# The seam between two segments of a hybrid decoder layer: T1 summed inside the recurrence, two weight quarters exchange homes, GpSimd's root first, the last rows of o in a place of their own

### What is the reference?

```python
h = rms_norm(x, norm_w) * (1 + scale) + shift           # SEQ 2048 x D_MODEL 1024
proj = h @ w_in
aq, ak, av, ag, rq, rf, ri, rg = split(proj)
attn = sliding_window_attention(aq, ak, av, sinks) * silu(ag)
f = lb + (1 - lb) * sigmoid(rf)
rec = hgrn2_chunkwise(rq, f, ri)                        # 8 heads, key and value width 128, chunks of 64
rec = rms_norm(rec, rec_norm_w) * silu(rg)
out = x + gate * (concatenate([attn, rec]) @ w_out)
```

### Which lines change?

It concerns the seam alone (unit `n` = 3, which is `GU`), but for one line on GpSimd.

- For unit 3, B12 and B22 exchange homes (`quarter`, `SEAM_HOME`). B12 is loaded at step 13 into `g_raw3`, B22 after the last `rmix_ok` into `g_raw1`. The two loads of unit 4 exchange places in the SP queue accordingly.
- T1 is summed on VectorE at step 16, ahead of `a_T`'s masked copy.
- On ScalarE the first three `copy_p1` stand ahead of `mix_copy` of quad 14 and of the squares of quad 15; `weights_hi(3, 2)` stands ahead of S1's high part; the last `mix_copy` behind it.
- On VectorE the last `r_mix` (now `mix_rows`) stands behind A22's modulation and S1's sum, and `weights_lo(3, 2)` ahead of S1's low part.
- The last rows go to `o_last`, so S1's high part no longer waits for the last store.
- On SP, B21 is issued between A21 and A22 instead of behind both; it still waits for `kout_ok`, and A22 now stands behind that wait.
- GpSimd at step 15 of segment 0 takes the root ahead of `k_out`'s subtraction, as it did in segment 1.

```diff
+        o_last = place(AT_C + HALF * 4, "o_last", [P, QUAD])
...
+        SEAM_HOME = {B12: B22, B22: B12}
+
+        def quarter(n, q):
+            return g_raw[SEAM_HOME.get(q, q) if n == GU else q]
+
+        def o_rows(s, t):
+            return o_last if s + 1 < SEGS and t == REC_T - 1 else o_T[t % 2]
...
-                    load_quarter(n + 1, B12)
+                    load_quarter(n + 1, B22 if n == GU else B12)
...
-                    load_quarter(n + 1, B22)
+                    load_quarter(n + 1, B12 if n == GU else B22)
...
                 if s + 1 < SEGS:
-                    load_quarter(GU * (s + 1), B12)
+                    load_quarter(GU * (s + 1), B22)
...
                 if t == 13:
                     sp.wait_ge(lo_ok[1], w_parts(s, *unit_of(RHEADS - 1), 2))
-                    load_quarter(n, B22)
+                    load_quarter(n, B12)
...
                     sp.wait_ge(rq_ok, base + REC_T)
-                    for k in (K1, K2):
-                        sp.dma_start(h_f[:, k, T2], x_T_d[:, k, T2]).then_inc(xq_in[2], 16)
+                    sp.dma_start(h_f[:, K1, T2], x_T_d[:, K1, T2]).then_inc(xq_in[2], 16)
                     sp.wait_ge(kout_ok, base + REC_T)
                     load_quarter(n, B21)
+                    sp.dma_start(h_f[:, K2, T2], x_T_d[:, K2, T2]).then_inc(xq_in[2], 16)
...
                     for b in range(2):
-                        geq(act, rec_out[b], s * 16 * (REC_T // 2))
+                        geq(act, rec_out[b], s * 16 * (REC_T // 2 - b))
                     hi(s_hi[S1][:], s_f[S1][:])
-                weights_hi(n, 2)
+                if n == GU:
+                    mix_copy(s - 1, REC_T - 1)
+                else:
+                    weights_hi(n, 2)
...
+                    if s + 1 < SEGS and t == REC_T + 1:
+                        for c in range(3):
+                            copy_p1(s + 1, GU * (s + 1), c)
                     if t >= 3 and not (s + 1 == SEGS and t == REC_T):
                         mix_copy(s, t - 3)
...
                         mix_squares(s, t)
-                        for c in range(3):
-                            copy_p1(s + 1, GU * (s + 1), c)
...
                             copy_p1(s + 1, GU * (s + 1), 3)
-                            mix_copy(s, REC_T - 1)
+                            weights_hi(GU * (s + 1), 2)
...
-                weights_t1(n)
+                if n == GU:
+                    mix_rows(s - 1, REC_T + 1)
+                    weights_lo(n, 2)
+                else:
+                    weights_t1(n)
                 if u == 0:
                     lo(s_lo[S1][:], s_f[S1][:], s_hi[S1][:], o0 + 3)
-                weights_lo(n, 2)
+                if n != GU:
+                    weights_lo(n, 2)
...
+                    if s + 1 < SEGS and t == REC_T:
+                        weights_t1(GU * (s + 1))
                     if 1 <= t <= REC_T:
                         waits_alone(dve, (ak_ok, T), (o_ok, T - 1))
...
-                    root_first = s + 1 == SEGS and t == REC_T - 1
+                    root_first = t == REC_T - 1
```

More of the change, by code:

```diff
@@ L485, in load_quarter @@
                 at = ((n % GU) * 4 + q) * GQ
-                sp.dma_start(g_raw[q][:].rearrange("p k n -> p (k n)"), w_in[:, at:at + GQ]).then_inc(b_in[q], 16)
+                sp.dma_start(quarter(n, q)[:].rearrange("p k n -> p (k n)"), w_in[:, at:at + GQ]).then_inc(b_in[q], 16)
             def load_mod(i, halves=(0, 1)):
@@ L655, in spill @@
                     sp.wait_ge(ot_ok, base + t + 1)
-                    sp.dma_start(mixed_Tf[:, ATT_F + h, s * SEG + j * QUAD:s * SEG + (j + 1) * QUAD], o_T[t % 2][:]
+                    sp.dma_start(mixed_Tf[:, ATT_F + h, s * SEG + j * QUAD:s * SEG + (j + 1) * QUAD], o_rows(s, t)[:]
                                  ).then_inc(rec_out[t % 2], 16)
@@ L1308, in weights_hi @@
                     act.wait_ge(t4_ok, 2 * n + 2)
-                src = g_t2[w_slot(n, e)] if e == 3 else g_raw[q]
+                src = g_t2[w_slot(n, e)] if e == 3 else quarter(n, q)
                 act.activation(g_hi[w_slot(n, e)][:], src[:], ACT.Copy).then_inc(whi_ok, 1)
@@ L1515, in mix_copy @@
                 geq(act, rec_out[b], 16 * (s * (REC_T // 2) + t // 2))
-                act.activation(o_T[b][:], mix_bank(s, t)[:, :], ACT.Identity, scale=rec_col[:, 0:1]).then_inc(ot_ok, 1)
+                act.activation(o_rows(s, t)[:], mix_bank(s, t)[:, :], ACT.Identity, scale=rec_col[:, 0:1]).then_inc(ot_ok, 1)
             def out_hi(n, e, p):
@@ L1786, in weights_t1 @@
                 dve.wait_ge(wlo_ok, PRODS * n + 1)
-                dve.tensor_tensor(g_raw[B11][:], g_raw[B12][:], g_raw[B11][:], ALU.subtract).then_inc(t1_ok, 1)
+                dve.tensor_tensor(quarter(n, B11)[:], quarter(n, B12)[:], quarter(n, B11)[:], ALU.subtract).then_inc(t1_ok, 1)
             def weights_t2(n):
@@ L1793, in weights_t2 @@
                 dve.wait_ge(b_in[B22], 16 * (n + 1))
-                dve.tensor_tensor(g_t2[w_slot(n, 3)][:], g_raw[B22][:], g_raw[B11][:], ALU.subtract).then_inc(t2_ok, 1)
+                dve.tensor_tensor(g_t2[w_slot(n, 3)][:], quarter(n, B22)[:], quarter(n, B11)[:], ALU.subtract).then_inc(t2_ok, 1)
             def weights_t3(n):
-                dve.tensor_tensor(g_raw[B12][:], g_raw[B22][:], g_raw[B12][:], ALU.subtract).then_inc(t3_ok, 1)
+                dve.tensor_tensor(quarter(n, B12)[:], quarter(n, B22)[:], quarter(n, B12)[:], ALU.subtract).then_inc(t3_ok, 1)
             def weights_t4(n):
                 dve.wait_ge(wlo_ok, PRODS * n + 2)
-                dve.tensor_tensor(g_raw[B21][:], g_raw[B21][:], g_raw[B22][:], ALU.subtract).then_inc(t4_ok, 1)
+                dve.tensor_tensor(quarter(n, B21)[:], quarter(n, B21)[:], quarter(n, B22)[:], ALU.subtract).then_inc(t4_ok, 1)
                 dve.wait_ge(t4_ok, 2 * n + 1)
-                dve.tensor_tensor(g_raw[B21][:], g_raw[B21][:], g_raw[B11][:], ALU.add).then_inc(t4_ok, 1)
+                dve.tensor_tensor(quarter(n, B21)[:], quarter(n, B21)[:], quarter(n, B11)[:], ALU.add).then_inc(t4_ok, 1)
             def lo(dst, src, hi, at):
@@ L2147, in carry_states, with mix_rows @@
                                              ALU.mult, ALU.add).then_inc(st_ok, 1)
+            def mix_rows(s, t):
+                T, b = s * REC_T + t, t % 2
+                dve.wait_ge(orinv_ok, 2 * (T - 1))
+                dve.wait_ge(rgs_ok, T - 1)
+                geq(dve, rmt_ok, T - 3)
+                for q in range(QB):
+                    dve.scalar_tensor_tensor(r_mix[b][:, q, :], bank[7][:, tokens(q)], o_rinv[:, q:q + 1],
+                                             rg_w[b][:, q, :], ALU.mult, ALU.mult).then_inc(rmix_ok, 1)
             def out_lo(n, e, p):
@@ L2320, in recurrence @@
                         gate_half(t // 2 - 2)
-                    if t >= 2:
-                        dve.wait_ge(orinv_ok, 2 * (T - 1))
-                        dve.wait_ge(rgs_ok, T - 1)
-                        geq(dve, rmt_ok, T - 3)
-                        for q in range(QB):
-                            dve.scalar_tensor_tensor(r_mix[b][:, q, :], bank[7][:, tokens(q)], o_rinv[:, q:q + 1],
-                                                     rg_w[b][:, q, :], ALU.mult, ALU.mult).then_inc(rmix_ok, 1)
+                    if t >= 2 and not (s + 1 < SEGS and t == REC_T + 1):
+                        mix_rows(s, t)
                     if s + 1 == SEGS and t == REC_T - 1:
```

### What did one profiled run look like?

The page is one execution under the profiler, slowest core; times in us unless marked ns, Lnnn a source line. Parts: engine busy times, 40 slices in busy tenths (PEclk is TensorE's granted clock), DMA queues, the critical chain, the costliest instruction groups (busy, mean ns, idle before and its releaser), DMA issues.

```text
span 1841.1 us, 29466 instructions
## 1 busy us (share of the span) xinstructions
PE 1799.2 (98%) x10368; PEld 1508.8 (82%) x10368; DVE 1287.9 (70%) x2628; ACT 986.9 (54%) x2127; POOL 536.1 (29%) x857
## 2 busy tenths in 40 slices
PE   6999999999999999989999999999999999999999
PEld 4788888888878888868888888887888887888887
DVE  7966467777766566678546677775775557987987
ACT  5622226877775665542322577877656555343341
POOL 1000026777723323300002467763333221000000
PEclk9999999999999999999999999999999999999999
DMA  9143232222223344344143322131432238378352
GB/s 354 69 160 108 99 119 88 74 73 63 58 96 98 107 140 127 112 152 155 48 147 108 108 74 73 36 88 33 169 107 75 64 129 291 118 250 286 110 177 92
DMA packets 158497, 222.36 MB, mean 121 GB/s; under 512 B 11792, under 2 KB 104336, under 8 KB 150672
## 3 DMA queue, kind: packets, MB, share of 16 engines
q1 hardware_dynamic: 158352, 220.49, 35.8%
HBM read 163.18 MB, written 57.28 MB: 120 GB/s over the span
## 4 chain that ended last, share of the span: by engine, by line
PE 91%; DVE 3%; issue 2%; ACT 1%; DMA 1%; POOL 1%; SPq 0%; DVEq 0%; POOLq 0%; ACTq 0%
PE bank L889 71%; PE bank L1046 3%; PE bank L1035 3%; PE bank L1067 3%; PE bank L1128 2%; PE bank L1100 2%; PE bank L1115 2%; PE bank L1093 1%; PE bank L999 1%; PE bank L1142 1%; DMA g_raw<-in_w_in 1%; PE bank L1117 1%; PE bank L1084 0%; DMA raw<-in_w_in 0%; PE bank L1002 0%
## 5 line engine op out<-in xcount | busy, mean ns | idle before, releaser
L889 PE MATMUL bank<-h_hi,w_hi 128*128 128x512 f32 x512 | 206.6, 403 | 0.2
L889 PE MATMUL bank<-h_lo,w_hi 128*128 128x512 f32 x512 | 199.9, 390 | 0.0
L889 PE MATMUL bank<-h_hi,w_lo 128*128 128x512 f32 x512 | 199.6, 390 | 0.0
L889 PE MATMUL bank<-wq_hi,h_hi 128*128 128x384 f32 x512 | 176.9, 346 | 0.5 <-issue 0.5
L889 PE MATMUL bank<-ob_hi,oa_hi 128*128 128x512 f32 x448 | 175.0, 391 | 0.0
L889 PE MATMUL bank<-ob_hi,oa_lo 128*128 128x512 f32 x448 | 174.4, 389 | 0.0
L889 PE MATMUL bank<-ob_lo,oa_hi 128*128 128x512 f32 x448 | 174.3, 389 | 0.0
L889 PE MATMUL bank<-wq_hi,h_lo 128*128 128x384 f32 x512 | 172.0, 336 | 0.0
L889 PE MATMUL bank<-wq_lo,h_hi 128*128 128x384 f32 x512 | 171.3, 334 | 0.0
L1310 ACT ACTIVATE g_hi<-g_raw 128x2048 fp32r<-128x2048 f32 x36 | 68.9, 1915 | 165.2 <-PE bank L889 155.9
L1465 ACT ACTIVATE sm<-sm,neg_m 128x257 f32<-128x257 f32 x256 | 127.4, 504 | 18.0 <-DVE neg_m L2025 18.0
(11 more groups left out here) (254 smaller groups left out, 4838.4 us busy)
## 6 DMA issues: line engine op xcount, KB each, us to landing
g_raw<-in_w_in SPq DMA_DIRECT2D x24, 1024.0 KB, 6.1
raw<-in_w_in SPq DMA_DIRECT2D x16, 1024.0 KB, 7.9
o_lower<-mixed_cols SPq DMA_DIRECT2D x32, 512.0 KB, 6.2
nat_rows<-u SPq DMA_DIRECT2D x48, 256.0 KB, 2.6
raw<-in_w_in SPq DMA_DIRECT2D x8, 1536.0 KB, 6.7
o_upper<-in_w_out SPq DMA_DIRECT2D x24, 512.0 KB, 8.2
wa<-in_w_ada SPq DMA_DIRECT2D x8, 1024.0 KB, 10.8
g_q<-gate_cols SPq DMA_DIRECT2D x64, 128.0 KB, 2.5
```

Source lines behind the costliest of these rows:

```text
L889: mm = pe.matmul(dst, a, b, start=(first and m == 0), stop=(last and m == 2), **more)
```

### How long did it take before?

| what | us |
|---|---|
| median of three runs | 1844.21 |
| the profiled execution, its own time | 1842.9 |
| its span | 1841.1 |
| TensorE busy in the span | 1799.2 (98%) |
| VectorE, ScalarE, GpSimd busy | 1287.9, 986.9, 536.1 |
| granted TensorE clock, mean | 0.995 of full |

### What was predicted before the run?

TensorE bounds the kernel (91% of the chain), losing 8.76 us in three seam waits plus low clock. Terms 0.9 + 3.1 + 4.3 + 3.5 - 0.6 = 11.2 us give 1833.0 from a median of 1844.2; range 1830 to 1838.

### Faster or slower?

Run time went down by 0.64%.

| | before | after |
|---|---|---|
| median, us (four runs each, side by side) | 1843.09 (1840.73 to 1845.28) | 1831.35 (1830.42 to 1833.2) |
| the profiled execution, own time and span | 1842.9, 1841.1 | 1830.42, 1828.6 |
| TensorE busy, mean granted clock | 1799.2, 0.995 | 1793.6, 0.998 |

The ratio is 0.9936, 95% interval 0.9923 to 0.995: 11.7 us less by the medians. The prediction said 1833.0 in a range of 1830 to 1838, and 11.2 less. The time lies in the range. It remains to show whether it came about for the predicted reasons.

What follows compares the result with a forecast made beforehand.

Steps and rivals of the forecast that it cites:

- root first: At step 15 GpSimd's root goes ahead of k_out, held by h_lo: r_mix 0.9 us earlier, s_in wait keeps 0.5.
- B21 and copies, product 1's wait: Before product 1, B21 between A21 and A22 and copies first: TensorE's whole wait of 3.08 us goes.
- product 2's wait: Before product 2, T1 early, its high part first and o_last: all 4.27 us of wait go, 1.3 to spare.
- new wait at the transposes: At quad 15's transposes the last r_mix, behind S1's sum with the root held, makes TensorE wait 0.6 us.
- clock: After the starts of products 1 and 2 the lower clock costs 1.9 and 1.8 us; both go, taken as 3.5.
- The prediction's sign for a root that is not held: On GpSimd at step 15: a root that begins before h_lo ends would show it is not held.
- the first rival: Transfers of A21, A22, B21 end together, B21 landing with A22: gain 10.3, 1833.9 to 1836 us; chance 0.26.
- The 0.5 that was to spare: Before product 1: first copy ends at 795.4, TensorE free at 795.9, so the wait goes with 0.5 us spare.
- Costed at nothing: Seam effects counted as nothing: T1's sum at step 16, B22 in B12's slot, T2, product 3's weights, unit 4's loads.
- Nothing was given back: Rival, no change: the 11 us return as waits of a later stage; 1841 to 1846 us; chance 0.07.
- the point at which it would decide: Rival, slower: A22's late landing decides from 804.4 us; at 809 the kernel takes 1849 us; chance 0.05.
- the prediction's sign of 0.5 or less for this wait: Sign of being right: TensorE's wait for s_in, 1.41 us before, at 0.5 or less.

Runs made afterwards that it cites:

- e1: Changed kernel with GpSimd's root of step 15 behind k_out again; seam 99.32 us against 98.20; 1835.39 us.
- 8: Changed kernel with VectorE's h_lo of step 15 moved behind q_dec; seam 102.62 us against 98.20; 1836.11 us.
- 2: Changed kernel with loads queued A21, A22, B21 as before; seam 99.49 us against 98.20; 1835.47 us.
- 3: Changed kernel with quad 14's rows and quad 15's squares ahead of product 0's copies again; seam 99.16 us against 98.20; 1831.12 us.
- 4: Kernel before with T1's move, o_last and the last r_mix's place alone; root, B21, copies as before; seam 102.17 us; 1837.16 us, ratio to before 0.9965.
- 9: Changed kernel with A21 on its own semaphore count and q_dec ahead of r_mix at step 15; seam 98.14 us; 1831.24 us, ratio to before 0.993.
- 5: Changed kernel with the last r_mix ahead of A22's modulation and S1's sum again; seam 101.96 us against 98.20; 1836.41 us.
- 6: Changed kernel without o_last: last rows in o_T1, S1's high part waiting for their store; seam 105.77 us against 98.20; 1840.55 us.
- 7: Changed kernel with T1 summed behind the last r_mix instead of at step 16; seam 101.14 us against 98.20; 1837.76 us.
- 10: Changed kernel unedited, timed again beside the kernel before; seam 98.21 us; 1831.9 us, ratio to before 0.9931.

### Why was the prediction right, point by point?

Starts are taken behind the scan of quad 15, before and after.

| step | predicted | measured |
|---|---|---|
| root first | 0.9 | state outputs 10.59 to 9.47: 1.1; undone (e1): 1.12 |
| B21 and copies, product 1's wait | 3.1, none left | product 1 28.38 to 24.45: 3.93, less 1.1: 2.8, 0.26 left |
| product 2's wait | 4.3 | 4.27, none left |
| new wait at the transposes | 0.6 | 0.25 |
| clock | 3.5 | 1.7 (products 1 to 2) + 1.7 (behind) = 3.4 |
| sum | 11.2 | 11.35 |

The sum fits better than its terms, and that is luck: a gain 0.3 too large before product 1 and a loss 0.35 too large at the transposes cancel each other.

The two lines of the clock: from product 1 to product 2 it was 17.52 before and is 11.79 after (36.24 less 24.45), 5.73 less: 4.27 of the wait, less 0.25 at the transposes, and 1.71; from product 2 to T1 of unit 4 it was 63.65 and is 61.96.

**Root.** Right, mechanism and size. The squares end at 772.25 (772.04 + 0.21) and the root's first row begins at 772.40, but it ends only at 773.61, with `h_lo` (773.55). So it is held, and 8 shows by what. The Trainium skill (GPSIMD Engine Reference, Specifications), which names contention from VectorE's instructions with two SBUF inputs, agrees. The prediction's sign for a root that is not held, that it begins before `h_lo` ends, was badly chosen: in these traces a held row begins as usual and lasts longer.

The step left out one wait. SP's stream starts 1.12 earlier, and B21, now second in it, comes to the wait for `kout_ok` before that is fulfilled. `kout_ok` counts GpSimd's last multiplication of the step. Before, this was:

```profile
778.57 1.28 POOL L2505 TENSOR_TENSOR k_out<-k_f,k_out 128x512 f32<-128x512 f32 x1
```

It ended 8.35 behind the scan before and 8.22 after (776.92 + 1.28), about when it did, as the prediction says; only the subtraction ends later, 5.73 instead of 4.47. So SP stood 0.94 ahead of B21's load, and A22 behind it.

**B21.** Put on the axis of before, which is 1.52 later (771.50 less 769.98), B21 landed at 789.8 and A22 at 792.3, for 789.6 and 792.0. That B21 is so near is luck in part: by the wait for `kout_ok` it was issued some 0.7 later than the step took it to be, but landed 10.0 after its issue and not 10.5. The order of the landings, the point on which the first rival hung, was as issued, and 2 shows that it follows from the issue. Of the 2.8, B21's place and the copies' are worth 1.29 and 0.96 alone (2, 3). The 0.5 that was to spare was not there: A22 was 0.3 late, the first copy with it, and TensorE was free 0.2 sooner. But the 0.26 that is left hardly hangs on them. Where product 1 did wait for the copy (before, 2, 3 and 4), it starts 0.63 to 0.66 behind the copy's start. In 9 it starts 1.14 behind it and in 8 3.09, and TensorE's timeline shows the 0.26 there too; here in 8:

```profile
800.94 0.47 PE L898 MATMUL bank<-g_hi,h_hi 128*128 128x512 f32 x1 [0.26 <-issue]
```

**The last `r_mix` and the transposes.** Right in kind and too large by 0.35: `o_var` was held 0.8 of its 0.99, until S1's sum ended at 797.88, and `r_mix` began 1.18 later, not 1.41.

**T1, T1's high part first, `o_last`.** Right. Product 2 starts at 807.74 on the axis of before, for 807.85, with `s_lo` done 1.6 ahead. 5, 6 and 7 show that each of the parts is needed.

**Costed at nothing.** `a_T` follows T1 without idle time. Product 3 starts without a wait. ScalarE stands 5.33 later on, at 807.12, behind SP's wait for the last store, and no other engine waits for it.

**Clock.** Right in sum: no wait of a microsecond is left, and no low clock. Its grounds, two waits of 3 us and more and one of 1.41, were thinner than they looked, as the last section says: the clock also fell behind waits of 2.

**Rivals.** The transfers landed apart. Nothing was given back: the one new wait later is 0.26 for `state` in segment 1, and the seam's 11.35 stand in the medians. A22's landing, 12.16 after issue, is far from the point at which it would decide. (The prediction's "no transfer here took over 12.3" holds for the seam alone: elsewhere in the trace before the longest transfer took 17.0, still well under the 24 needed.)

**Open.** What the 0.26 before product 1 hangs on, these runs don't show. After 9 little can be expected of removing it: there product 1 started 0.49 earlier, and the time was lost again at the transposes, to S1's sum.

### What carries over to other kernels?

Follow each wait of the bounding engine back to its last releaser, and then ask which is next: here three waits had three chains, and a wait went only where every edge of its chain was moved, so undoing one edge brought back half of it or more (experiments 5 to 7), and shortening the next chain moved its gain into the one after (9). Count the lower clock behind a wait with the wait: it was 3.4 of 11.35 us. Loads on one queue are best issued in the order in which their users need them (1.29 here, experiment 2), and a small operation on GpSimd that begins beside a running two-input operation on VectorE is to be counted at that operation's end (experiment 8).

### What did the runs show of the hardware that was not expected?

**How completely GpSimd stands.** Rows of the same form took 0.19 alone and 1.21, 0.99 and 1.78 beside a VectorE operation on two SBUF tiles; `k_out` 1.04 and 3.17; `o_rinv` 1.01 and 2.92 (in e4 and e7). The excess is about the part of VectorE's 2.29 that was still to run: 1.59 of 1.72 in 9, 2.13 of 2.27 for `k_out` before. In these rows the operation that began second stood, and in 8 that was once VectorE's, 2.85 instead of 2.29 beside a `k_inv` of which 0.71 was still to run.

**The clock and the wait's length.** TensorE ran at 1.2 GHz for some microseconds behind waits of 1.99 (e4), 2.16 (e5), 3.08 and 4.27 (before), 3.46 (e8) and 5.12 (e6), and at 2.4 GHz behind waits of 1.41 (before), 1.48 (e3), 1.63 (e2) and 1.81 (e4), but also behind 2.71 (e7). So the length of the wait alone does not tell whether the clock falls; what else decides, these runs don't show.

**Idle time before a row is not the row's lateness.** With the root first, TensorE's wait for `s_in` was 0.26 to 1.41 in different executions (e3, e5), while the row itself started at 9.46 or 9.47 behind the scan: what varied was when TensorE came there. So the prediction's sign of 0.5 or less for this wait was met in the first profile (0.32) and missed by 0.51 in the second (10), with the root equally early.
